# Prompt attention: GpSimd marks and folds the first of the four searched rows, VectorE sums the 832 folded marks

## The chip, the core and the metric

The kernel runs on one core of a Trainium2 chip. The metric is the device time of one execution in microseconds. Five engines work side by side and meet at semaphores: TensorE (PE, with its weight loads as PEld), VectorE (DVE), ScalarE (ACT), GpSimd (POOL) and the DMA queues, of which SyncE (SP) issues most.

## The reference, cut to what matters

One step of a decoder trunk: input projection, sparse attention and a state-space scan side by side, output projection, a mixture of experts. The change lies in the attention over the prompt of 2048 tokens. For each query an indexer scores every key that it may see, the 256 best are kept, and only they enter the softmax:

```python
score = jnp.where(admissible[None], score, -jnp.inf)
_, idx = lax.top_k(score, topk)          # topk = 256
...
logits = jnp.where(valid[:, :, None, None, :], logits + bias, -jnp.inf)
p = jax.nn.softmax(logits, axis=-1).astype(v_sel.dtype)
o = jnp.einsum('btgrk,btkgd->btgrd', p, v_sel)
```

## The kernel before, in words

`attend_prompt` (from line 1775) takes the 2048 queries in 16 tiles of 128. The masks of tiles 0 to 11 come from memory. Those of the last four tiles are made here, while the earlier tiles are attended: their scores stand in four rows of `sc` (`row_of(0)` to `row_of(3)`, with 1664, 1792, 1920 and 2048 keys for each of 128 queries), and a search by bits finds the 256th best score of each query. A step of the search sets a candidate threshold per query, counts how many scores pass it, and settles one bit; there are 31 steps.

The attention itself goes in units u = 4 j + c: tile j (0 to 15) and pair c (0 to 3) of heads. For each piece of up to 512 keys TensorE makes scores for two heads (line 2267), VectorE adds the mask and takes the maximum (line 2193), and after the last piece it makes the row's maximum (line 2198); ScalarE does the exponentials (line 2025), TensorE turns them (line 2279), ScalarE copies them out (line 2015), and TensorE multiplies by the values (line 2290). GpSimd prepares the mask of the last piece, with the bias of near keys added, two units ahead: `nearest(u + 2)`, one copy and one addition for each of two heads (lines 1945 and 1946); it waits until VectorE has read the last piece of unit u, since there are two buffers. Three more jobs of GpSimd come once per tile: `inverse_out` at c = 1 (a DMA, line 1951), `inverse_in` at c = 2 (two DMAs, line 1959) and `scale` at c = 3 (a multiplication, line 1965, and a DMA, line 1967).

The order on each engine is its program order, written out by hand. The search runs in units 15 to 43: one step in each, two in units 17 and 18. On VectorE a unit goes: the two maxima of the first piece, `count` of row 0, the two maxima of the second piece, `count` of row 1, further pieces if there are any, then `settle` (lines 2091 and 2093) and `candidate` (line 2085) for the next step. A `count` (line 2076) is one instruction over the whole row, which compares, writes the marks and adds them up. ScalarE counts rows 2 and 3 (line 1999), from the candidate on, and `settle` waits for it. From unit 36 on, each unit starts with a step of a second, small search, `sampled`: from unit 37 on it makes its own candidate (line 2150), and from unit 38 on it takes the bit before into account (lines 2156 and 2158), both ahead of a count (line 2142). Unit 44 ends the large search (`threshold`).

```python
            def settle(step):
                v.drain()
                v.wait_ge(acnt_ok, step + 1)
                v.tensor_tensor(took[:], cnt[:], lim[:], ALU.is_le)
```

Of the kernel before, what the change touches and what calls it, by code (L numbers as in the profile page):

```python
# [6 lines left out]
F32 = mybir.dt.float32  # L7
# [3 lines left out]
ALU = mybir.AluOpType  # L11
# [1763 lines left out]
def attend_prompt(nc, io, keep):  # L1775
# [5 lines left out]
    with Alloc(nc, "ap") as a:  # L1781
# [19 lines left out]
        ub, xb, cand, took = (a.sb(n, [P, GROUP], I32) for n in ("ub", "xb", "cand", "took"))  # L1801
        lo16, hi16 = a.sb("lo16", [P, SHARE], I32), a.sb("hi16", [P, SHARE], I32)
        cnt, lim, need, low = (a.sb(n, [P, GROUP]) for n in ("cnt", "lim", "need", "low"))
# [12 lines left out]
        qi_in = [a.sem(f"qi_in{s}") for s in range(GROUP)]  # L1816
        q_in = [a.sem(f"q_in{i}") for i in range(2)]
        cand_ok, acnt_ok, part_ok, sum_ok = (a.sem(n) for n in ("cand_ok", "acnt_ok", "part_ok", "sum_ok"))
        s_ok, ttr_ok, nm_ok, exp_ok, tp_ok, pt_ok, pv_ok, rr_ok, ost_ok = (
            a.sem(n) for n in ("s_ok", "ttr_ok", "nm_ok", "exp_ok", "tp_ok", "pt_ok", "pv_ok", "rr_ok", "ost_ok"))  # L1820
        rr_st, r_in = a.sem("rr_st"), a.sem("r_in")
# [4 lines left out]
        def keys(s):  # L1826
            return GW * H + P * (s + 1)

        def row_of(s):
            at = sum(keys(j) for j in range(s))  # L1830
            return sc[:, at:at + keys(s)]
# [58 lines left out]
        def search_steps(u):  # L1890
            return range(STEP0[u], STEP0[u + 1])
# [33 lines left out]
        @block.gpsimd  # L1925
        def _(pool):
            def nearest(u):

                j, c = order[u]
                i = TILE[j]  # L1930
                o, w = pieces(i)[-1]
                near = min(w, 2 * P)
                if c == 0:
                    if i < GROUP * H:
                        pool.wait_ge(mk_in[j % 2], 16 * (j // 2 + 1))
                    else:
                        pool.wait_ge(masked, i - GROUP * H + 1)
                if u < PAIRS:
                    pool.wait_ge(bias_in[c], 32)
                if u >= 2:  # L1940
                    j2, c2 = order[u - 2]
                    pool.wait_ge(ttr_ok, 2 * (piece0[j2] + len(pieces(TILE[j2])) * (c2 + 1)))
                for e in range(2):
                    if w > near:
                        pool.tensor_copy(last[:, u % 2, e, 0:w - near], mask_of(i)[:, o:o + w - near])
                    pool.tensor_tensor(last[:, u % 2, e, w - near:w], mask_of(i)[:, o + w - near:o + w],
                                       bias[:, c + PAIRS * e, 2 * P - near:2 * P], ALU.add).then_inc(near_ok, 1)

            def inverse_out(j):
                pool.wait_ge(rr_ok, j + 1)  # L1950
                pool.dma_start(io["rrT"][j].rearrange("h q -> q h"), rr[:, j % 2, :], allow_slow_non_contiguous=True).then_inc(rr_st, 16)

            def inverse_in(j):
                pool.wait_ge(rr_st, 16 * (j + 1))
                if j:
                    pool.wait_ge(scaled, j)
                both = io["rrT"][j].rearrange("(g c) q -> g (c q)", g=KVH)
                for g in range(KVH):
                    pool.dma_start(R[HD * g:HD * g + HD, :], both[g:g + 1, :].to_broadcast([HD, 512])).then_inc(r_in, 16)

            def scale(j):
                i = TILE[j]
                pool.wait_ge(r_in, 32 * (j + 1))
                pool.wait_ge(ost_ok, j + 1)
                pool.tensor_tensor(ost[:, j % 2, :], ost[:, j % 2, :], R[:], ALU.mult).then_inc(scaled, 1)
                pool.wait_ge(scaled, j + 1)
                pool.dma_start(io["attT"][:, :, i * P:(i + 1) * P].rearrange("c p t -> p c t"),
                               ost[:, j % 2, :].rearrange("p (c t) -> p c t", c=PAIRS)).then_inc(att_st[j % 2], 16)

            nearest(0)  # L1970
            nearest(1)
            for u, (j, c) in enumerate(order):
                if j and c == 1:
                    inverse_out(j - 1)
                if j and c == 2:
                    inverse_in(j - 1)
                if j and c == 3:
                    scale(j - 1)
                if u + 2 < len(order):
                    nearest(u + 2)  # L1980
            inverse_out(TILES - 1)
            inverse_in(TILES - 1)
            scale(TILES - 1)
            pool.wait_ge(att_st[0], 16 * TILES // 2)
            pool.wait_ge(att_st[1], 16 * TILES // 2)
# [62 lines left out]
        def _(v):  # L2048
# [25 lines left out]
            def count(tiles, op):  # L2074
                for s in tiles:
                    v.tensor_scalar(hits[s][:, 0:keys(s)], row_of(s), cand[:, s:s + 1].bitcast(F32), None, op, ALU.add, accum_out=cnt[:, s:s + 1])  # L2076
# [7 lines left out]
            def candidate(step):  # L2084
                v.scalar_tensor_tensor(cand[:], ub[:], bits_i[:, step:step + 1], xb[:], ALU.bitwise_or, ALU.bitwise_xor)
                v.drain().then_inc(cand_ok, 1)

            def settle(step):
                v.drain()
                v.wait_ge(acnt_ok, step + 1)  # L2090
                v.tensor_tensor(took[:], cnt[:], lim[:], ALU.is_le)
                v.drain()
                v.scalar_tensor_tensor(ub[:], took[:], bits_i[:, BITS + 1 + step:BITS + 2 + step], ub[:], ALU.logical_shift_left, ALU.bitwise_or)
                v.drain()
# [82 lines left out]
            def pair(j, c):  # L2177

                u, i = PAIRS * j + c, TILE[j]
                mask = mask_of(i)  # L2180
                if c == 0 and i < GROUP * H:
                    v.wait_ge(mk_in[j % 2], 16 * (j // 2 + 1))
                todo = pieces(i)
                for p, (o, w) in enumerate(todo):
                    use = use_piece(j, c, p)
                    for e in range(2):
                        h = c + PAIRS * e
                        added = mask[:, o:o + w]
                        if p + 1 == len(todo):
                            v.wait_ge(near_ok, 2 * u + e + 1)  # L2190
                            added = last[:, u % 2, e, 0:w]
                        v.wait_ge(s_ok, 2 * use + e + 1)
                        v.tensor_tensor_reduce(L[:, u % 2, e, o:o + w], SB[:, 2 * (use % 2) + e, 0:w],  # L2193
                                               added, 1.0, -3.0e38, ALU.add, ALU.max,
                                               m2[:, h, p:p + 1]).then_inc(ttr_ok, 1)
                        v.drain()
                        if p + 1 == len(todo):
                            v.tensor_reduce(nm[:, h:h + 1], m2[:, h, 0:len(todo)], AX.X, ALU.max, negate=True).then_inc(nm_ok, 1)  # L2198
                    if search_steps(u):
                        if len(todo) == 1:  # L2200
                            count((0, 1), ALU.is_lt)
                        elif p < 2:
                            count((p,), ALU.is_lt)
                    if p == 1 and SUM0[u + 1] == SUM0[u] + 2:
                        sampled(SUM0[u] + 1)

            index_scores(0)
            for u, (j, c) in enumerate(order):
                if SUM0[u + 1] > SUM0[u]:
                    sampled(SUM0[u])  # L2210
                pair(j, c)
                if u + 1 < FIRST:
                    index_scores(u + 1)
                    if u % PAIRS == PAIRS - 2:
                        count((u // PAIRS,), ALU.is_ge)
                for step in search_steps(u)[1:]:
                    settle(step - 1)
                    candidate(step)
                    count((0, 1), ALU.is_lt)
                for step in search_steps(u)[-1:]:  # L2220
                    settle(step)
                    if step + 1 < BITS:
                        candidate(step + 1)
                if u + 1 == BEGIN:
                    sign()
                    candidate(0)
                if c == 0 and j:
                    inverse(j - 1)
                if u == CUT:
                    threshold()  # L2230
                if CUT < u <= GROUP * H * PAIRS - 1:
                    for part_ in range(4):
                        if part_ * (GROUP * H * PAIRS - 1 - CUT) // 4 == u - CUT - 1:
                            mask_part(0, part_)
                if GROUP * H <= j < TILES - 1:
                    mask_part(j + 1 - GROUP * H, c)
# [1147 lines left out]
```

## Time and profile before

| what | value |
|---|---|
| median of 3 runs | 3319.18 us (3318.74 to 3327.46) |
| the profiled execution, its own time | 3318.59 us |
| its span, first to last instruction | 3316.8 us |
| busy, TensorE | 2759.5 us (83%) |
| busy, VectorE | 1629.8 us (49%) |
| busy, ScalarE | 1036.4 us (31%) |
| busy, GpSimd | 813.4 us (25%) |

Shares of the span are means over stages that have different limits. The search takes the stretch from 1207 to 1505 us of the span, and for this change only that stretch is read. Waits, drains and semaphores are not counted as busy. On GpSimd a row of the timeline shows in brackets how long the engine had stood idle and what released it.

### The profile page before, as it was taken

The page shows a single profiled execution, that of the slowest core. Times are in us where ns is not written, and L with a number is a line of the kernel's source. Part 1 is how long each engine was busy: PE and PEld are TensorE (multiplying, and loading weights), DVE is VectorE, ACT ScalarE, POOL GpSimd, SP SyncE. Part 2 cuts the span into 40 slices and gives each one's busy share as a digit, 9 for nine tenths or more (in the row PEclk, how much of TensorE's full clock was granted, in tenths as well). Part 3 has the DMA queues.
Part 4 walks back from the last instruction along what each step waited for, and adds up shares of the span by engine and source line. Part 5 has one row for each costly group of instructions (what it writes and reads, how often), then busy time and mean ns, then how long its engine had stood idle before and what let it go on. Part 6 is the DMA issues. An engine that isn't in the chain of part 4 may idle for free. (4 is left out here: it accounts for less than half of the span.)

```text
span 3316.8 us, 43110 instructions
## 1 busy us (share of the span) xinstructions
PE 2759.5 (83%) x14178; PEld 1349.1 (41%) x14179; DVE 1629.8 (49%) x3740; ACT 1036.4 (31%) x1887; POOL 813.4 (25%) x940
## 2 busy tenths in 40 slices
PE   7999998895976566777995779995999999999960
PEld 3545444352543234554664544442333333333320
DVE  1137377685876688888883424444111111111117
ACT  1123264464335469874663310110000000000002
POOL 1403122032541233323333300000211211211226
PEclk9999999997878788988998989997999999999985
DMA  6010101011332211100005835542887768877758
GB/s 210 27 52 20 67 13 36 34 35 42 113 107 75 65 32 45 37 26 14 20 14 167 258 115 195 179 140 99 294 306 263 244 247 297 284 278 265 261 184 337
DMA packets 239488, 456.08 MB, mean 138 GB/s; under 512 B 39212, under 2 KB 92958, under 8 KB 239342
## 3 DMA queue, kind: packets, MB, share of 16 engines
q1 hardware_dynamic: 195838, 334.50, 29.3%
q0 software_dynamic: 27872, 89.48, 8.7%
q10 hardware_dynamic: 15632, 30.29, 2.4%
q8 instruction: 75, 1.23, 0.2%
q14 instruction: 71, 0.58, 0.1%
HBM read 368.53 MB, written 85.65 MB: 137 GB/s over the span
## 5 line engine op out<-in xcount | busy, mean ns | idle before, releaser
L779 PE MATMUL pj_cm<-pj_xT,pj_w 128*64 128x512 f32 (+1 forms) x1216 | 396.4, 600 | 5.7 <-ACT pj_xst L677 3.2
L3093 DVE TENSOR_TENSOR ex_hid<-ex_sg,ex_pgu 128x256 f32<-128x256 f32 x83 | 34.9, 421 | 586.4 <-ACT ex_sg L3053 586.4
L3122 PE MATMUL ex_pgu<-pre_down_wgu,ex_xT 128*64 128x512 f32 x1312 | 293.0, 599 | 13.6 <-DVE ex_xT L3089 13.6
L3122 PE MATMUL ex_pgu<-ex_wgu,ex_xT 128*64 128x512 f32 x1344 | 297.7, 595 | 0.4 <-issue 0.4
L779 PEld LDWEIGHTS pj_cm<-pj_xT,pj_w 128*64 128x64 f32 (+1 forms) x1216 | 153.8, 164 | 240.7 <-issue 231.4
L2267 PE MATMUL ap_SB<-keep_kT,ap_qs 64*128 64x512 f32 (+3 forms) x640 | 164.7, 619 | 51.9 <-DVE ap_m L2193 43.2
L2279 PE MATMUL ap_TB<-keep_const,ap_L 128*128 128x128 f32 x1088 | 168.9, 298 | 45.0 <-ACT ap_PT L2015 42.1
L2015 ACT ACTIVATE ap_PT<-ap_TB 128x512 f32<-128x512 f32 (+3 forms) x320 | 154.6, 529 | 148.3 <-PE ap_TB L2279 147.0
L2290 PE MATMUL ap_OB<-ap_PT,keep_V 128*64 128x128 f32 x2176 | 152.6, 300 | 46.2 <-ACT ap_PT L2015 46.2
L3045 POOL DMA_INDIRECT ex_xg<-xn,ex_cur x168 | 161.0, 958 | 104.2 <-issue 104.2
L2279 PEld LDWEIGHTS ap_TB<-keep_const,ap_L 128*128 128x128 f32 x1088 | 125.5, 149 | 149.5 <-issue 59.0
L703 ACT ACTIVATE se_U<-se_sc,se_cand 128x512 bf16<-128x512 f32 (+4 forms) x141 | 162.1, 1151 | 59.5 <-DVEq L525 59.3
L504 DVE TENSOR_SCALAR_CACHE_REDUCE se_U<-se_sc,se_cand 128x384 bf16<-128x384 f32 (+7 forms) x162 | 164.9, 1050 | 12.6
L3057 ACT ACTIVATE ex_hT<-ex_ph 128x256 f32<-128x256 f32 x83 | 31.8, 383 | 439.5 <-issue 438.5
L3042 POOL COPY ex_cur<-pre_rows 128x2 int32 x84 | 15.4, 183 | 618.1 <-DVE ex_xT L3089 617.9
L3122 PEld LDWEIGHTS ex_pgu<-pre_down_wgu,ex_xT 128*64 128x64 f32 x1312 | 91.1, 138 | 186.4 <-issue 172.4
L2025 ACT ACTIVATE ap_L<-ap_L,ap_nm 128x128 f32<-128x128 f32 (+15 forms) x128 | 153.0, 1198 | 36.1 <-DVE ap_nm L2198 32.1
L3122 PEld LDWEIGHTS ex_pgu<-ex_wgu,ex_xT 128*64 128x64 f32 x1344 | 92.9, 137 | 175.3 <-issue 175.3
L3053 ACT ACTIVATE ex_sg<-ex_pgu 128x256 f32<-128x256 f32 x83 | 31.8, 383 | 405.3 <-PE ex_pgu L3122 405.3
L2290 PEld LDWEIGHTS ap_OB<-ap_PT,keep_V 128*64 128x64 f32 x2176 | 135.2, 151 | 55.7 <-ACT ap_PT L2015 43.9
L3138 PE MATMUL ex_py<-ex_wd,ex_hT 128*64 128x512 f32 x672 | 153.1, 598 | 2.3 <-ACT ex_hT L3057 2.3
L2076 DVE TENSOR_SCALAR_CACHE_REDUCE ap_marks<-ap_sc,ap_cand 128x1664 bf16<-128x1664 f32 (+1 forms) x72 | 145.8, 2032 | 5.5
(552 smaller groups left out, 4630.8 us busy)
## 6 DMA issues: line engine op xcount, KB each, us to landing
pre_down_wgu<-in_w_gate SPq DMA_DIRECT2D x16, 2048.0 KB, 9.4
pre_down_wgu<-in_w_up SPq DMA_DIRECT2D x16, 2048.0 KB, 14.9
pre_down_wd<-in_w_down SPq DMA_DIRECT2D x16, 2048.0 KB, 9.2
ex_wgu<-in_w_gate SPq DMA_DIRECT2D x16, 2048.0 KB, 9.0
ex_wgu<-in_w_up SPq DMA_DIRECT2D x16, 2048.0 KB, 14.8
ex_wd<-in_w_down SPq DMA_DIRECT2D x16, 2048.0 KB, 9.6
yslot<-ex_y ACTq DMA_DIRECT2D x166, 128.0 KB, 6.5
pj_x<-in_x_prompt SPq DMA_DIRECT2D x16, 512.0 KB, 5.2
```

Source lines behind the costliest of these rows:

```text
L504: v.tensor_scalar(hits[s][:, 0:keys(h, s)], row_of(h, s), cand[:, s:s + 1].bitcast(F32), None, op, ALU.add, accum_out=cnt[:, s:s + 1])
L703: act_e.activation(hits[s][:, 0:keys(h, s)], row_of(h, s), ACT.Sign, bias=cand[:, s:s + 1].bitcast(F32), scale=-1.0, accum_out=cnt[:, s:s ...
L779: mm = pe.matmul(cm[u % 2][cols * n:cols * n + cols, 0:width_], w[:, k, c0:c0 + cols], xT[:, k, 0:width_], start=(k == 0), stop=(k == KD - 1))
L2015: s_.activation(PT[:, e, o:o + w], TB[t % 2][:, 0:w], ACT.Copy).then_inc(pt_ok, 1)
L2025: s_.activation(L[:, u % 2, e, 0:n], L[:, u % 2, e, 0:n], ACT.Exp, bias=nm[:, h:h + 1], accum_out=rs[:, j % 2, h:h + 1]).then_inc(exp_ok, 1)
L2076: v.tensor_scalar(hits[s][:, 0:keys(s)], row_of(s), cand[:, s:s + 1].bitcast(F32), None, op, ALU.add, accum_out=cnt[:, s:s + 1])
L2267: pe.matmul(SB[:, 2 * (use % 2) + e, 0:w], qs[hs, j % 2, c, :], keep["kT"][hs, o:o + w], start=True, stop=True).then_inc(s_ok, 1)
L2279: mm = pe.transpose(TB[t % 2][:, at:at + P], L[:, u % 2, e, o + at:o + at + P], ident)
L2290: mm = pe.matmul(OB[HD * e:HD * e + HD, P * c:P * c + P], keep["V"][:, kb, HD * e:HD * e + HD], PT[:, e, P * kb:P * kb + P], start=(kb == ...
L3045: pool.indirect_dma_start(xg[:, hh, :], None, quarters, bass.IndirectOffsetOnAxis(ap=cur[:, hh:hh + 1], axis=0)).then_inc(sm["xg_in"], 16)
L3122: mm = pe.matmul(pgu[BR * t:BR * t + BR, :], xT[:, k, :, :], wgu[par][:, k, :, 256 * t:256 * t + 256], start=(k == 0), stop=(k == KD - 1))
L3138: mm = pe.matmul(py[BR * t:BR * t + BR, :], hT[:, k % 2, k // 2, :], wd[par][:, k, 512 * t:512 * t + 512], start=(k == 0), stop=(k == 3))
```

## The change

The count of row 0 leaves VectorE's stream. GpSimd gets `fold(step)`: it waits for the candidate, compares the 1664 scores of row 0 with it and writes the marks as bf16, waits for its own instruction, and adds the second half of the marks to the first. VectorE gets `count_folds(step)` ahead of `settle`: it waits for the fold and adds up 832 values. Row 1 is counted after the first piece instead of the second. On GpSimd the first step of a unit stands ahead of the unit's other jobs, a second step behind them.

```diff
+            def fold(step):
+                pool.wait_ge(cand_ok, step + 1)
+                if step:
+                    pool.wait_ge(folds_read, step)
+                pool.tensor_scalar(hits[0][:, 0:keys(0)], row_of(0), cand[:, 0:1].bitcast(F32), None, ALU.is_lt).then_inc(marked, 1)
+                pool.wait_ge(marked, step + 1)
+                pool.tensor_tensor(hits[0][:, 0:keys(0) // 2], hits[0][:, 0:keys(0) // 2], hits[0][:, keys(0) // 2:keys(0)],
+                                   ALU.add).then_inc(folded, 1)
...
             for u, (j, c) in enumerate(order):
+                for step in search_steps(u)[0:1]:
+                    fold(step)
                 if j and c == 1:
                     inverse_out(j - 1)
...
                 if u + 2 < len(order):
                     nearest(u + 2)
+                for step in search_steps(u)[1:]:
+                    fold(step)
...
+            def count_folds(step):
+                v.wait_ge(folded, step + 1)
+                v.tensor_scalar(hits[0][:, keys(0) // 2:keys(0)], hits[0][:, 0:keys(0) // 2], 0.0, None, ALU.add, ALU.add,
+                                accum_out=cnt[:, 0:1]).then_inc(folds_read, 1)
+
             def settle(step):
+                count_folds(step)
                 v.drain()
                 v.wait_ge(acnt_ok, step + 1)
...
                     if search_steps(u):
-                        if len(todo) == 1:
-                            count((0, 1), ALU.is_lt)
-                        elif p < 2:
-                            count((p,), ALU.is_lt)
+                        if p == 0:
+                            count((1,), ALU.is_lt)
...
                 for step in search_steps(u)[1:]:
                     settle(step - 1)
                     candidate(step)
-                    count((0, 1), ALU.is_lt)
+                    count((1,), ALU.is_lt)
```

## Rows read from the trace of the kernel before

**Rows 1.** Windows, by tile: stretch, length, busy time of each engine, TensorE's clock, DMA.
```profile
1207.10:1255.46 48.36, 27.20 (x175) 18.55 (x175) 43.38 (x97) 42.41 (x65) 14.59 (x25) 0.69 0.14 38
1255.46:1287.91 32.45, 21.10 (x174) 14.18 (x175) 29.17 (x69) 30.52 (x51) 12.52 (x21) 0.95 0.15 38
1287.91:1321.44 33.53, 23.52 (x185) 16.13 (x185) 30.25 (x70) 30.81 (x47) 12.50 (x21) 0.86 0.14 42
1321.44:1357.56 36.12, 26.12 (x227) 17.93 (x224) 31.32 (x69) 32.64 (x48) 12.51 (x21) 0.95 0.14 37
1357.56:1397.66 40.10, 31.46 (x249) 21.87 (x249) 35.28 (x86) 35.38 (x56) 12.43 (x21) 0.87 0.11 31
1397.66:1505.00 107.34, 81.90 (x638) 57.82 (x635) 94.86 (x225) 81.00 (x121) 25.05 (x43) 0.88 0.10 30
```

**Rows 2.** Timeline of VectorE, unit 20: start, length, engine, line, instruction.
```profile
1255.24 0.22 DVE L2085 SCALAR_TENSOR_TENSOR ap_cand<-ap_ub,ap_bits_i,ap_xb 128x4 int32<-128x4 int32 x1
...
1259.58 0.69 DVE L2193 CUSTOM_DVE_ANT_0 ap_L<-ap_SB,ap_last 128x512 f32<-128x512 f32 x1
...
1260.44 2.07 DVE L2076 TENSOR_SCALAR_CACHE_REDUCE ap_marks<-ap_sc,ap_cand 128x1792 bf16<-128x1792 f32 x1
...
1262.59 0.16 DVE L2091 TENSOR_TENSOR ap_took<-ap_cnt,ap_lim 128x4 int32<-128x4 f32 x1
...
1263.12 0.22 DVE L2085 SCALAR_TENSOR_TENSOR ap_cand<-ap_ub,ap_bits_i,ap_xb 128x4 int32<-128x4 int32 x1
```

**Rows 3.** Waits, 1207 to 1505 us: total, times, longest.
```profile
POOL ap_last L1945 <- DVE ap_m L2193: 191.0, 30, 10.2
...
DVE ap_took L2091 <- ACTq L2044: 1.9, 5, 1.0
```

**Rows 4.** Line 2076, VectorE's count: shortest/median/longest ns, first and last start.
```profile
L2076 DVE TENSOR_SCALAR_CACHE_REDUCE ap_marks<-ap_sc,ap_cand x72: 1937/2070/2346, 1117.6 to 1517.9; 128x1664 bf16<-128x1664 f32 x33, 128x1792 bf16<-128x1792 f32 x33, 128x1920 bf16<-128x1920 f32 x3, 128x2048 bf16<-128x2048 f32 x3
```

**Rows 5.** Five lines of GpSimd: shortest/median/longest ns, first and last start, shapes.
```profile
L401 POOL TENSOR_SCALAR pj_x<-pj_x,pj_rstd x17: 2837/2842/2853, 16.2 to 760.4; 128x1024 f32<-128x1024 f32 x16, 32x1024 f32<-32x1024 f32 x1
...
L416 POOL TENSOR_SCALAR pj_tap<-pj_xst,pj_cw x36: 1559/1562/1989, 111.5 to 713.8; 128x512 f32<-128x512 f32 x36
...
L414 POOL TENSOR_SCALAR pj_act<-pj_xst,pj_cw x12: 762/763/783, 110.7 to 706.8; 128x512 f32<-128x512 f32 x12
...
L1946 POOL TENSOR_TENSOR ap_last<-ap_mk,ap_bias x96: 450/723/2452, 1099.2 to 1534.0; 128x256 f32<-128x256 f32 x88, 128x128 f32<-128x128 f32 x8
...
L1945 POOL COPY ap_last<-ap_mk x80: 279/390/3730, 1142.1 to 1530.3; 128x256 f32<-128x256 f32 x72, 128x128 f32<-128x128 f32 x8
```

**Rows 6.** Timeline of GpSimd, tile 5, the jobs that come once per tile.
```profile
1264.03 0.92 POOL L1951 DMA_DIRECT2D rrT<-ap_rr  x1 [1.57 <-DVE ap_rr L2165]
...
1272.91 1.08 POOL L1959 DMA_DIRECT2D ap_R<-rrT  x2 [2.54 <-DMA rrT<-ap_rr]
...
1278.22 1.27 POOL L1965 TENSOR_TENSOR ap_ost<-ap_ost,ap_R 128x512 f32<-128x512 f32 x1
1279.78 0.82 POOL L1967 DMA_DIRECT2D attT<-ap_ost  x1 [0.29 <-POOL ap_ost L1965]
```

**Rows 7.** Timelines of VectorE and GpSimd, units 22 and 42: small instructions of VectorE.
```profile
1278.32 1.18 DVE L2091 TENSOR_TENSOR ap_took<-ap_cnt,ap_lim 128x4 int32<-128x4 f32 x1
...
1482.98 0.39 POOL L1945 COPY ap_last<-ap_mk 128x256 f32<-128x256 f32 x1
...
1483.07 0.32 DVE L2091 TENSOR_TENSOR ap_took<-ap_cnt,ap_lim 128x4 int32<-128x4 f32 x1 [1.00 <-ACTq L2044]
```

**Rows 8.** Timelines of VectorE and GpSimd, start of unit 40, with the small search.
```profile
1445.62 0.26 DVE L2085 SCALAR_TENSOR_TENSOR ap_cand<-ap_ub,ap_bits_i,ap_xb 128x4 int32<-128x4 int32 x1
...
1446.29 0.28 DVE L2158 TENSOR_TENSOR keep_ub<-keep_ub,ap_dtook 128x1 int32<-128x1 int32 x1
1446.64 0.22 DVE L2150 SCALAR_TENSOR_TENSOR ap_dcand<-keep_ub,ap_bits_i,keep_xb 128x1 int32<-128x1 int32 x1
...
1445.83 0.72 POOL L1946 TENSOR_TENSOR ap_last<-ap_mk,ap_bias 128x256 f32<-128x256 f32 x1
```

More of the change, by code:

```diff
@@ L1818, in attend_prompt @@
         cand_ok, acnt_ok, part_ok, sum_ok = (a.sem(n) for n in ("cand_ok", "acnt_ok", "part_ok", "sum_ok"))
+        marked, folded, folds_read = (a.sem(n) for n in ("marked", "folded", "folds_read"))
         s_ok, ttr_ok, nm_ok, exp_ok, tp_ok, pt_ok, pv_ok, rr_ok, ost_ok = (
```

## The prediction

> **What bounds the kernel now.** I read the windows by tile first. In the stretch of the search VectorE is the fullest engine or level with ScalarE: in tile 5 both are busy for 29 to 31 of 32.45 us, TensorE for 21, GpSimd for 12.5 [rows 1]. What VectorE's busy time leaves out is drains: the timeline of a unit shows it going from one instruction to the next, from the end of one candidate (1255.46) to the end of the next (1263.34) in 7.88 us [rows 2]. The waits agree: in these 298 us VectorE waited for ScalarE's counts 1.9 us in all, while GpSimd sat 191.0 us waiting for VectorE [rows 3]. So until tile 6 VectorE's instruction stream sets the period; from tile 7 on ScalarE ends its counts just as VectorE asks for them (those five waits lie there), and less of a saving can pass through. Outside the search nothing changes, and a shift in its end moves the kernel's end by as much.
>
> **What is removed and added on VectorE.** A count of 1664 values goes and one of 832 comes, 31 times. Counts of 1664 and 1792 take 1.94 and 2.07 us [rows 4], so an element costs 1.04 ns and an instruction 0.21 us; 832 cost 1.07 us and the accumulator's read 0.08. Between bounds of 0.21 us (only the fixed part) and 1.94 (no gain), I take 1.07, the same instruction at the same pace. If the fold is always ready, a unit saves 0.8 us. Moving row 1's count forward costs nothing by itself: it is the same instruction, a place earlier.
>
> **What is added on GpSimd.** Marking is a tensor_scalar of one operation over 1664 elements. The trace has this form twice: 1.56 us for 512 elements, 2.84 for 1024 [rows 5], which makes 2.49 ns an element and 0.29 us fixed, so 4.43 us. The same instruction with two operations takes 0.76 us for 512 [rows 5]; at its pace marking would take about 2.1 us, and at the copy's (0.28 and 0.39 us for 128 and 256) 1.6. I take 4.43, the row of the same form. No row has a comparison or bf16 here, so I allow 1 us more above. The addition of 832 is a tensor_tensor: 0.45 and 0.72 us for 128 and 256 [rows 5] make 2.13 ns an element and 1.95 us; at the copy's pace it would be 0.9. The wait between the two, for GpSimd's own signal, is 0.29 us as before its DMA [rows 6]. Together a fold holds GpSimd for 6.67 us.
>
> The page "GPSIMD Engine Reference" of the Trainium skill (section Engine selection) has one-input work on GpSimd at roughly line rate, which with the clock it states would make marking 1.4 us as an estimate, and the sum below nearly nothing. The copy goes so here; the two rows of marking's form do not, at nearly three times the copy's cost per element.
>
> **The new chain, tiles 4 to 8.** GpSimd cannot start before the candidate, and VectorE cannot settle before the fold. Behind GpSimd's wait queue the jobs that come once per tile, their DMAs and nearest(u + 2); nearest has two units of slack at VectorE, so only its time counts. Behind VectorE's wait queue settle, the candidate and the next unit's maxima, for which TensorE's score buffers and ScalarE's exponentials wait. In unit 20 the last maximum ends 4.8 us after the candidate [rows 2]; with a fold of 6.8 us from the candidate (0.1 for the signal) VectorE waits some 2 us.
>
> For a tile GpSimd then has four folds (26.7 us), four nearest of 2.2 (8.9) and the jobs of rows 6: 0.92 + 1.08 + 1.27 + 0.29 + 0.82 = 4.4. That is 40.0 us, and with half a microsecond in which it waits for a candidate 40.5: GpSimd becomes the bound, since after a fold VectorE needs only 2.1 to 2.6 us to the candidate while GpSimd needs 2.2 and more for its other jobs. Against 32.45, 33.53, 36.12 and 40.10 us of tiles 5 to 8 [rows 1] this adds 8.0 + 7.0 + 4.4 + 0.4, some 20 us.
>
> The first window holds units 15 to 19 with seven steps in 48.36 us [rows 1]. GpSimd has seven folds (46.7), five nearest (11.2), the jobs of two tiles (2.4 of the earlier, 4.4) and, behind the second steps of units 17 and 18, where it has nothing else, twice 2.1 us of waiting: 68.9, of which some 2.4 fall behind the last candidate. That is 66.5, 18 us more. **Early part: 38 us.**
>
> **The collision from unit 37 on.** VectorE's tensor_tensor of four columns takes 0.16 us [rows 2], but 1.18 when GpSimd's multiplication of 1.27 us is in flight, and ends with it [rows 6, 7]. A copy of one input does the same: GpSimd's from 1482.98 to 1483.37 holds the small instruction of 1483.07 until 1483.39 [rows 7], and an addition ending at 1446.55 holds line 2158 until 1446.57 [rows 8]. A count of 2.07 us, beside which nearest runs in every unit, keeps its median [rows 2, 4]. So a VectorE instruction with two inputs in SBUF stands still while GpSimd reads SBUF, for the whole of GpSimd's instruction. The page "SBUF — State Buffer" (Who interferes with whom) of the Trainium skill states this of any GpSimd instruction that reads SBUF; none of these rows has a tensor_scalar beside such an instruction.
>
> In units 20 to 35 nothing of that kind stands between the candidate and the fold's end. In units 37 to 43 the small search does: line 2158 starts 0.41 us after the candidate and line 2150 0.76 us after it [rows 8], and GpSimd begins to mark at 0.1. VectorE would stand until marking ends, 4.2 us later, ahead of its whole unit. Line 2150 may then be held by the addition too, another 1.9 us; there is a gap of about 0.3 us between the two GpSimd instructions, so I leave that for the range. With the saved 0.8 us, seven units lose 3.4 each: **24 us**. GpSimd's work hides there, as the last window gives each unit some 13 us [rows 1].
>
> **The sum.** 38 + 24 = 62 us on the profiled execution's 3318.6, which is 0.6 below the median of the runs: 3381 us, slower by 1.9%. A measurement of this kernel tells about 0.3% (10 us) from no change.
>
> **Rivals.** *Marking is cheap (not slower).* It decides at the point where the fold ends by the last maximum, 4.8 us after the candidate: marking of up to 2.4 us. At the two-operation row's pace, 2.1 us, GpSimd's tile falls to about 31 us and VectorE leads again. A unit then saves 0.8 but its settle, which used to come after row 1's count, now runs beside nearest's copies and additions and is held about 0.5: 0.3 gained, 4 us in tiles 5 to 7. The second steps of units 17 and 18 wait for a fold instead of a count: 3 us lost. The small search stands for 1.8 us instead of 4.2, less 0.8 saved: 7 us lost. In all 6 us: 3325. The two-operation row and the skill's line rate speak for it, the rows of the same form against it. Should marking moreover not hold up the small search, those 7 us turn into a gain of up to 6 and the kernel is faster by some 7 us, at the edge of what can be told; with a sum at its lower bound also, by 12.
>
> *Marking is dearer, or the collision holds twice (slower still).* One more microsecond of marking is paid in about 27 steps up to unit 35, less in tile 8, and again in the seven late units: about 30 us, 3411. The second hold costs 7 x 1.9 = 13, 3394. TensorE's clock stood at a mean of 0.69 in the window in which it was busy for 27 of 48 us [rows 1], so a slower search may also cost some of TensorE's 2.4 GHz; TensorE has a third of the stretch to spare.
>
> *The collision is not there, but marking is slow.* Then only the early 38 us come, less up to 4 saved late: 3354. Nothing in the rows speaks for it but that no tensor_scalar is among them.
>
> **How the numbers follow.** The forecast and its near variants (3354 to 3394) have 0.62, the dearer ones 0.16, cheap marking 0.16 with no change or a small loss, a gain 0.06. The predicted time is the likeliest, 3381. The range runs from cheap marking, 3325, to a microsecond more of marking, 3412, and leaves a little under 0.2 outside. Cheap marking lies just inside the 10 us, so most of its chance is "same": faster 0.06, same 0.14, slower 0.80.
>
> **What would show it.** Right, step by step: GpSimd's row of marking near 4.4 us and of the addition near 1.95; VectorE's sum near 1.1; windows of tiles 5 and 6 near 40 us with GpSimd busy for most of them, and a wait of some 2 us of VectorE on the fold in each unit; line 2158 at 4 us and more in units 38 to 43, line 2150 in unit 37. Wrong: marking under 2.5 us, VectorE without waits on the fold, line 2158 at 0.16 to 0.3 beside marking, or TensorE's clock falling for whole tiles so that the period follows TensorE.

## The result and the profile after

The changed kernel takes 3369.66 us (median, 3359.94 to 3373.17) against 3319.99 for the kernel before: the ratio is 1.014, with a 95% interval of 1.0113 to 1.0167, or 38 to 55 us. Forecast were 62 us more (3381 us), range 3325 to 3412. Line numbers up to 1818 stay; behind it they move by 1 to 20, so VectorE's settle is now lines 2111 and 2113, the candidate 2099, the small search 2170, 2176 and 2178.

The windows by tile, cut again from candidate to candidate (stretch, length, busy times of TensorE, its weight loads, VectorE, ScalarE and GpSimd, clock, DMA), answer to [rows 1]:

```profile
1201.74:1265.74 64.00, 29.55 (x174) 19.52 (x175) 39.20 (x97) 42.54 (x64) 57.71 (x37) 0.63 0.09 31
1265.74:1304.58 38.84, 24.69 (x181) 17.33 (x179) 27.42 (x70) 31.09 (x51) 37.30 (x30) 0.87 0.13 35
1304.58:1343.45 38.87, 25.91 (x189) 18.11 (x189) 28.51 (x70) 31.53 (x48) 37.33 (x30) 0.82 0.11 36
1343.45:1382.32 38.87, 25.24 (x219) 17.73 (x219) 29.58 (x69) 33.90 (x51) 37.33 (x30) 0.91 0.13 35
1382.32:1423.45 41.13, 30.84 (x250) 21.55 (x250) 32.41 (x86) 34.59 (x52) 39.14 (x34) 0.88 0.12 39
1423.45:1552.00 128.55, 90.03 (x644) 63.04 (x642) 101.91 (x227) 80.86 (x122) 75.76 (x60) 0.80 0.07 22
```

Three tiles with different amounts of attention now take the same 38.8 us, with GpSimd busy for 37.3 of it: where three different lengths become one, a single engine sets them. TensorE's clock is lower than in [rows 1] in three of these four tiles, but differs between tiles of one length, so it does not set them. Row by row against [rows 1] the stretch grew by 15.6, 6.4, 5.3, 2.8, 1.0 and 21.2 us, 52 in all: 31 up to tile 8 and 21 behind it. (Outside the search, where the code is the same, the traces of this study differ: unit 0 of one lies up to 11 us later than that of another, and what follows the search takes 1806 to 1819 us. The profiled execution of the changed kernel, the shortest of its four, is 5 us shorter ahead of the search and 5 us shorter behind it than that of the kernel before, so the two traces differ by 41 us in all. The pieces are therefore compared within this stretch.)

The instructions on the marks, from the view by tile (shortest/median/longest ns):

```profile
L1954 POOL TENSOR_SCALAR ap_marks<-ap_sc,ap_cand x31: 4468/4473/4496, 1201.9 to 1528.0; 128x1664 bf16<-128x1664 f32 x31
L1956 POOL TENSOR_TENSOR ap_marks<-ap_marks x31: 1753/1761/1767, 1206.5 to 1532.6; 128x832 bf16<-128x832 bf16 x31
L2104 DVE TENSOR_SCALAR_CACHE_REDUCE ap_marks<-ap_marks x31: 1008/1019/1021, 1208.2 to 1539.9; 128x832 bf16<-128x832 bf16 x31
```

Marking costs 4.47 us, the addition 1.76, VectorE's sum 1.02.

**The early part** is seen at the start of unit 20. First GpSimd's timeline (start, length, engine, line):

```profile
1266.09 0.41 POOL L1946 COPY ap_last<-ap_mk 128x256 f32<-128x256 f32 x1
...
1268.18 4.47 POOL L1954 TENSOR_SCALAR ap_marks<-ap_sc,ap_cand 128x1664 bf16<-128x1664 f32 x1
1272.73 1.76 POOL L1956 TENSOR_TENSOR ap_marks<-ap_marks 128x832 bf16<-128x832 bf16 x1
```

and VectorE's, in the same unit:

```profile
1274.52 1.02 DVE L2104 TENSOR_SCALAR_CACHE_REDUCE ap_marks<-ap_marks 128x832 bf16<-128x832 bf16 x1 [3.58 <-POOL ap_marks L1956]
```

The candidate is there at 1265.74, but GpSimd is still at the jobs of the unit before and marks only from 1268.18. VectorE is through with the unit at 1270.9 and stands 3.58 us until the fold is done. In the stretch this wait comes to 42.8 us in 20 steps, all of them up to unit 32:

```profile
DVE ap_marks L2104 <- POOL ap_marks L1956: 42.8, 20, 4.8
```

**The late part** is seen in unit 39. VectorE's timeline, where the bracket shows what an instruction had waited for; a hold inside an instruction shows as its length instead:

```profile
1464.72 3.11 DVE L2178 TENSOR_TENSOR keep_ub<-keep_ub,ap_dtook 128x1 int32<-128x1 int32 x1
...
1478.89 0.16 DVE L2111 TENSOR_TENSOR ap_took<-ap_cnt,ap_lim 128x4 int32<-128x4 f32 x1 [1.84 <-ACTq L2058]
```

GpSimd's, TensorE's and ScalarE's timelines between these two:

```profile
1464.43 4.47 POOL L1954 TENSOR_SCALAR ap_marks<-ap_sc,ap_cand 128x1664 bf16<-128x1664 f32 x1 [1.91 <-DVEq L2100]
```
```profile
1470.47 2.08 PE L2285 MATMUL ap_SB<-keep_kT,ap_qs 64*128 64x512 f32 x4 [3.16 <-DVE ap_m L2213]
```
```profile
1473.20 0.39 ACT L2029 ACTIVATE ap_PT<-ap_TB 128x256 f32<-128x256 f32 x1 [5.21 <-PE ap_TB L2297]
```

For comparison TensorE in unit 39 of the kernel before, and then TensorE's clock (the third figure from the end) during the four scores of the changed kernel:

```profile
1436.83 1.13 PE L2267 MATMUL ap_SB<-keep_kT,ap_qs 64*128 64x512 f32 x4 [3.15 <-DVE ap_m L2193]
```
```profile
1470.47:1472.55 2.08, 2.08 (x5) 0.57 (x6) 2.02 (x3) 0.00 (x0) 1.78 (x3) 0.50 0.00 0
```

Read in order: marking begins at 1464.43; an instruction of one column, of which the median over the trace is 0.16 us, takes 3.11. The maxima behind it release the score buffers late, so TensorE begins its next scores 6.2 us after the candidate instead of 4.3. It also runs them more slowly: 2.08 us at a granted clock of 0.50 (its 1.2 GHz level) instead of 1.13 at 1.00. So it was in all of units 37 to 42 (1.99 to 2.08 us, 0.50 to 0.53, against 1.13 to 1.20 us, 0.89 to 1.00 before). What lowers the clock is not shown: TensorE had stood 3.16 us just ahead, but in the kernel before it had stood 3.15 and kept 1.00. With the scores the turns queued behind them come late; ScalarE stands 5.21 us (3.69 before), counts rows 2 and 3 late, and VectorE stands once more, 1.84 us, at settle, where it did not wait in this unit before. The fold's end is no part of this: the addition follows the marking at once and lasts 1.76 us, so the fold was ready at 1470.75, and VectorE began to add up at 1476.03.

### The profile page after: what moved, and what is told of

It reads as the page before. It is cut to its first block and busy times, and to the rows that moved or that the text cites. A ratio compares the mean times of both kernels' runs of the same rounds, so it can differ in the third digit from the quotient of the medians.

```text
span 3358.2 us, 43202 instructions
## 1 busy us (share of the span) xinstructions
PE 2765.9 (82%) x14178; PEld 1355.3 (40%) x14179; DVE 1619.9 (48%) x3740; ACT 1038.1 (31%) x1887; POOL 1009.8 (30%) x1002
## 5 line engine op out<-in xcount | busy, mean ns | idle before, releaser
L3156 PE MATMUL ex_py<-pre_down_wd,ex_hT 128*64 128x512 f32 x656 | 147.7, 592 | 0.0
```

The source lines that it names most:

```text
L3156: mm = pe.matmul(py[BR * t:BR * t + BR, :], hT[:, k % 2, k // 2, :], wd[par][:, k, 512 * t:512 * t + 512], start=(k == 0), stop=(k == 3))
```

## The experiments

Medians are against the kernel before on the same chip: 3323.9 us for the first four, 3323.4 for the second four.

**A second operation in the marking.**

```diff
-pool.tensor_scalar(hits[0][:, 0:keys(0)], row_of(0), cand[:, 0:1].bitcast(F32), None, ALU.is_lt)
+pool.tensor_scalar(hits[0][:, 0:keys(0)], row_of(0), cand[:, 0:1].bitcast(F32), 1.0, ALU.is_lt, ALU.mult)
```

> Marking gets a second operation (times 1.0) and nothing else changes. Theory: the one-operation form costs 2.5 ns an element, the two-operation form 1.14, so marking falls from 4.47 us to about 2.1, the fold ends before the last maximum, GpSimd no longer bounds tiles 4 to 8 (tile 5 near 32 us instead of 38.8), and the small search stands 1.8 us instead of 4.3: about 3327 us. Rival: it is the comparison or the bf16 output that is slow, not the form: marking stays at 4.5 us or more, tile 5 at 38.8, the time at 3370.

Measured: 3411.4 us, ratio 1.0267 (1.0247 to 1.0287). Neither expectation holds in full: marking got dearer, not cheaper.

```profile
L1954 POOL TENSOR_SCALAR ap_marks<-ap_sc,ap_cand x31: 5874/5877/5897, 1215.6 to 1579.2; 128x1664 bf16<-128x1664 f32 x31
```

So the cheap row of two operations in [rows 5] does not go with the form alone (it multiplies and adds, with both numbers read from memory), and a second operation does not make this marking cheap. Which of its other properties makes that row cheap was not tried. The miss is a good dose test all the same: 1.40 us more of marking make tile 5 44.45 us long, 4 x 1.40 more than 38.84, and the kernel 38 us slower than the change (87.5 against 49.7 above before). In the traces the stretch up to unit 35 grew by 30.0 us (23 steps of 1.40 make 32), unit 36 by 2.2, and units 37 to 43 by 5.3, to 123.65 us.

```profile
1289.29:1333.74 44.45, 25.94 (x172) 16.52 (x172) 27.43 (x69) 30.43 (x49) 42.91 (x30) 0.77 0.10 31
```

**GpSimd marks, VectorE adds up all 1664 marks.**

```diff
-pool.tensor_scalar(..., ALU.is_lt).then_inc(marked, 1)
-pool.wait_ge(marked, step + 1)
-pool.tensor_tensor(..., ALU.add).then_inc(folded, 1)
+pool.tensor_scalar(..., ALU.is_lt).then_inc(folded, 1)
...
-v.tensor_scalar(hits[0][:, keys(0) // 2:keys(0)], hits[0][:, 0:keys(0) // 2], 0.0, None, ALU.add, ALU.add,
+v.tensor_scalar(hits[0][:, 0:keys(0)], hits[0][:, 0:keys(0)], 0.0, None, ALU.add, ALU.add,
```

> GpSimd marks but does not add the halves; VectorE adds up 1664 marks instead of 832. Theory (GpSimd's work bounds tiles 4 to 8): 1.85 us less for GpSimd and 0.9 more for VectorE per step, so tile 5 falls from 38.8 us to 33 to 34, while units 37 to 43 grow by up to 0.9 each: about 3350 us. Rival (VectorE's own wait for the marks is the chain, whatever else GpSimd does): the fold's addition and the longer sum trade evenly, tile 5 stays above 36 us and the time within 8 us of 3370.

Measured: 3350.9 us, ratio 1.0081 (1.0063 to 1.01). Tile 5, and then units 37 to 43 up to the first instruction of the threshold, which took 118.35 us in the changed kernel and 96.51 before:

```profile
1266.90:1301.64 34.74, 23.34 (x173) 15.75 (x172) 31.39 (x69) 30.22 (x49) 30.48 (x25) 0.85 0.14 38
1421.88:1538.43 116.55, 82.24 (x580) 57.61 (x582) 98.97 (x203) 72.94 (x110) 54.71 (x47) 0.80 0.07 21
```

Although VectorE got 0.86 us of work more per step and GpSimd's 1.84 fewer, tile 5 fell by 4.1 us and VectorE is its fullest engine again; up to unit 35 it now waits for the marks 5.4 us in 3 steps, instead of 42.8 us in 20 for the folds. GpSimd's work was the early bound, and without the addition it is one no longer. Tile 5 is still 2.3 us longer than before: VectorE is busy for 31.39 us instead of 29.17, and the small instructions of settle and candidate, which now stand beside GpSimd's copies, additions and multiplication in three of the four units, take 5.9 us in all instead of 3.4. The late stretch hardly moved, so its cause is another.

**The small search's two-input instructions ahead of the candidate.** `sampled_head` is the part of `sampled` ahead of its count; how `sampled` is divided for it is left out here.

```diff
                     settle(step)
                     if step + 1 < BITS:
+                        if SUM0[u + 2] > SUM0[u + 1]:
+                            sampled_head(SUM0[u + 1])
                         candidate(step + 1)
```

> In units 37 to 43 the small search's instructions with two inputs are issued ahead of the large search's candidate instead of behind it; its count stays where it was, and the marking as it is. Theory (VectorE stands while GpSimd marks): lines of the small search run in 0.2 us again, units 37 to 42 fall from 15 to 16.5 us to about 12, as before the change, and the time by some 20 us to about 3349. Rival (the late units are longer because the fold as a whole is awaited): units 37 to 42 stay at 15 to 16 us, the time within 4 us of 3370.

Measured: 3354.4 us, ratio 1.0089 (1.0064 to 1.0115). By the medians that is 30.5 us above before instead of 49.7; the stretch itself, free of what varies ahead of it, tells more. Units 37 to 43:

```profile
1449.05:1538.57 89.52, 68.98 (x574) 49.07 (x576) 73.76 (x202) 72.61 (x109) 66.91 (x54) 0.92 0.10 28
```

The same instructions, a place earlier in one stream, and the stretch falls from 118.35 to 89.52 us, even 7 below the kernel before. GpSimd does as much there as in the change (66.9 us), so the fold was covered; the hold cost the time, with what followed from it. TensorE's clock came back too: the four scores take 1.13 us at 1.00 in each of units 37 to 42.

**Both edits together.**

> Both edits: marking with a second operation, and the small search's instructions with two inputs ahead of the candidate. Theory: nothing of the loss is left but the second steps of units 17 and 18 (some 3 us) and small holds by the mask additions; the saving of 0.9 us a unit shows in tiles 5 to 7: 3310 to 3322 us. Rival (marking is slow for another reason): only the late part comes back, 3349.

Measured: 3380.0 us, ratio 1.0177 (1.0153 to 1.0201). The expectation fell with that of the dearer marking: tile 5 takes 44.45 us again, while units 37 to 43 take 94.44. The early and the late effect stay apart, but the dearer marking is not wholly covered in the late units: they take 4.9 us more than with the small search ahead alone. Why was not followed.

**Folds early alone and late alone.** Steps outside a range are counted by VectorE as before, in `fold`, `settle` and the counts of the pieces.

```diff
+        FOLDS = range(0, 23)     # early; late: range(23, 31)
...
             def fold(step):
+                if step not in FOLDS:
+                    return
...
-                count_folds(step)
+                if step in FOLDS:
+                    count_folds(step)
```

> Folds for steps 0 to 22 alone (units 15 to 35); steps 23 to 30 as in the kernel before. Theory: the loss of GpSimd's bound alone, 31 us: about 3352 us, with tile 5 at 38.8 us and units 37 to 43 at their old lengths. Rival (the early delay is given back later, since the late units are bound by ScalarE): under 3340.

> Folds for steps 23 to 30 alone, with the small search where the change left it, behind the candidate. Theory: the collision alone, 21 us: about 3342 us, units 37 to 42 at 15 to 16.5 us. Rival: under 3332.

Measured: early alone 3361.3 us, ratio 1.0111 (1.0096 to 1.0127), late alone 3339.3, ratio 1.0044 (1.0029 to 1.0059). Units 37 to 43 take 98.21 us with early folds alone; with late folds alone:

```profile
1411.96:1527.91 115.95, 83.26 (x588) 58.68 (x586) 92.95 (x204) 73.45 (x111) 66.82 (x54) 0.79 0.07 21
```

Each half loses on its own, 38 and 16 us, together 54 against 50 for the whole: within the intervals they add up, and nothing of the early loss is given back later. (From the first candidate to the threshold the traces say 35 and 19 us, against 52.)

The late folds alone also show what TensorE's clock is worth. The hold is the same as in the changed kernel, but in three units the four scores ran at a higher clock. Unit 39, as above, now at 1.00:

```profile
1447.80 1.13 PE L2295 MATMUL ap_SB<-keep_kT,ap_qs 64*128 64x512 f32 x4 [2.79 <-DVE ap_m L2218]
```

In units 37, 39 and 40 the scores took 1.35, 1.13 and 1.60 us here and 1.99, 2.08 and 2.08 in the changed kernel, and those units are longer there by 0.64, 0.94 and 0.47 us, as much as the scores. In units 38, 41 and 42, where both stood at 0.50 or 0.51, the lengths differ by 0.0 to 0.4. So the slower scores lie on the chain; over units 37 to 42 they add 5.5 us to the late part, as an estimate from their lengths before and after.

**Does the order of the small search do it alone?** The kernel before, with that one move.

> The kernel before, with only the small search's instructions with two inputs moved ahead of the candidate. No row is given to GpSimd. Theory: before the change these instructions were held 0.1 to 1 us at most, so moving them alone gives nothing that can be told: within 4 us of the kernel before. Rival (the order itself was the gain seen in units 36 to 43 with the head first): some 7 us faster.

Measured: 3325.3 us, ratio 1.0002 (0.9991 to 1.0014); units 37 to 43 take 97.51 us against 96.51. The move is worth nothing while GpSimd does not mark.

**Folds where they are covered.** Late folds, with the small search ahead.

> Folds for steps 23 to 30 alone (units 36 to 43), where a unit is longer than GpSimd's work, with the small search's instructions ahead of the candidate; steps 0 to 22 as in the kernel before. Theory: there the fold is covered and nothing collides, so units 36 to 43 keep the 0.9 us a unit that they showed (100 us instead of 108) and the kernel is 5 to 8 us faster than before, at the edge of what can be told. Rival (VectorE's saving there only turns into a wait for ScalarE's counts): within 2 us of before.

Measured: 3315.6 us, ratio 0.998 (0.997 to 0.9989): 4 to 10 us faster than before, the only kernel here that is faster than the kernel before; its stretch from the first candidate to the threshold is 7.5 us shorter. Its units 37 to 43:

```profile
1415.58:1505.47 89.89, 72.11 (x574) 51.95 (x576) 73.69 (x202) 72.85 (x109) 66.85 (x54) 0.89 0.10 28
```

The saving of 0.93 us a unit comes through in these late units, as it did there in the third experiment, because a unit of some 12 us covers GpSimd's 6.3 us of fold and 3.3 of other jobs, and VectorE no longer meets the marking.

## Why the prediction was right, point by point

The sign and both mechanisms were right: the measured 50 us lie inside the range, 12 below the forecast. Two terms were too large and two were missing, and in the late part they nearly cancel.

- **Marking** was forecast at 4.43 us from the rows of the same form and took 4.47. That choice between two rows a factor of two apart carried the prediction. The Trainium skill's "GPSIMD Engine Reference" (Engine selection) has one-input work at roughly line rate; 4.47 us for 1664 elements are more than three times the 1.4 us worked out from it, and the measurement decides.
- **The fold** was forecast at 6.67 us and held GpSimd for 6.3: the addition took 1.76 instead of 1.95, and the wait for its own signal 0.08 (1272.65 to 1272.73) instead of the 0.29 seen before a DMA. This is the term that was too large in the early part: four folds a tile make 1.4 us, and tile 5 took 38.84 instead of 40.5. The early part came to 31 us instead of 38; 23 folds, each 0.36 us shorter, make 8.
- **VectorE's wait** was forecast at some 2 us in each unit and came to 42.8 us in 20 steps, with 3.58 in unit 20, where GpSimd began 2.4 us late, behind `scale`.
- **The sum of 832** took 1.02 us, forecast 1.07: bf16 made it no faster than that.
- **The collision** was at line 2158 (now 2178) in units 38 to 43 and line 2150 (now 2170) in unit 37, as forecast, and the second hold did not come: line 2170 took 0.22 us in unit 39. The hold itself was forecast at 4.2 us and took 3.1. The late part still came to 21 us against 24, since the step "with the saved 0.8 us" failed: with the maxima late, TensorE and ScalarE fell behind too, and VectorE waited at settle for ScalarE's counts (14.1 us in seven steps, 1.4 before) instead of saving anything. That the sum came so near is luck: seven holds, each 1.1 us shorter, are 8 us less than forecast, and the lost saving and the slower scores put most of it back.
- **TensorE's clock** was named among the rivals and put aside, since TensorE has a third of the stretch to spare. For the early part that held. In the late part the scores behind the hold stand on the chain, and at 0.50 they cost an estimated 5.5 us of the 21.
- **The rival of cheap marking** fell with the 4.47 us; the row that it rested on does not owe its price to the form alone (first experiment). The rival without a collision (3354) falls with the third, which takes the collision out and only then comes to 3354 us.

## What to carry to other kernels

Work handed to an idle engine is free only while that engine's whole round, the new work plus its old jobs, fits into the period of the loop; here 9.6 us of GpSimd's round fitted into units of 12 us and not into units of 8. Fitting is not all: with marking alone the round was short enough, and tile 5 was still 2.3 us longer, by small instructions held. Before work goes to GpSimd, list which VectorE instructions with two inputs in SBUF will now stand beside it: moving three tiny ones, two of them of that kind, ahead of the signal that starts GpSimd was worth 29 us of the stretch. And price an instruction by a row of the same form and the same operations: a row with one operation more took half the time here (0.76 against 1.56 us), for a reason that its form does not tell.

## What the runs showed of the hardware that was not expected

A VectorE instruction held by GpSimd's marking is not held to the end of its row. The hold ends 3.40 us after marking starts, 1.07 us before the row ends, in all seven units of the changed kernel, of marking alone and of the late folds alone; with the second operation it ends 4.26 us after the start and 1.62 before the end (marking 5.88 us from 1495.80, line 2178 3.98 us from 1496.08, and so in all seven units). The row's end is not drawn out: the addition, which waits for marking to finish, starts 0.08 us behind it.

Copies and additions of GpSimd, in [rows 7, 8], held until 0.02 us after their row's end. The page "SBUF — State Buffer" (Summary: rules for kernel authors) of the Trainium skill says that the second of the two blocks until the first has finished; of copies and additions the trace agrees, and of this comparison, with bf16 written from 32-bit input, it holds for about three quarters of the row. Why was not tried.

A second operation on GpSimd was not free: times 1.0 added 1.40 us to 1664 elements, 0.84 ns each if it goes by the element; only this length was tried.
